# Column table split in two, x and four weight units stored contiguously, one group of products moved

**Profiler page.** One profiled execution on the slowest core, in us unless ns is written; L12 is line 12 of the kernel. 1 busy time (PEld: TensorE's weight loads), 2 busy tenths in 40 slices (PEclk: granted clock), 3 DMA queues, 4 the chain that ended last, 5 costly groups with the idle time before them and its releaser, 6 DMA issues.

```text
span 326.3 us, 4675 instructions; the slowest of 8 cores (323.5 to 326.3 us)
## 1 busy us (share of the span) xinstructions
PE 303.5 (93%) x1883; PEld 159.3 (49%) x1883; DVE 144.7 (44%) x346; ACT 114.9 (35%) x244; POOL 48.2 (15%) x71
## 2 busy tenths in 40 slices
PE   8999999999999998999999999999999999975673
PEld 3588888855435566555463423384733333221110
DVE  0847988996998836766562310132201101100001
ACT  1683438058987263053016532142302122000001
POOL 0000000000130389898500000000000000000000
PEclk9799999999999999999999999999999999999999
DMA  7999999999999999999999999999999999999971
GB/s 183 262 318 343 337 325 333 336 375 264 306 359 316 334 318 334 343 338 336 336 346 332 338 327 331 338 331 334 334 335 338 341 334 339 335 336 341 309 240 41
DMA packets 16010, 103.66 MB, mean 318 GB/s; under 512 B 1906, under 2 KB 2418, under 8 KB 4340
## 3 DMA queue, kind: packets, MB, share of 16 engines
q1 hardware_dynamic: 14976, 101.36, 93.2%
q10 hardware_dynamic: 1012, 2.00, 2.4%
HBM read 103.09 MB, written 0.26 MB: 317 GB/s over the span
## 4 chain that ended last, share of the span: by engine, by line
PE 71%; DMA 20%; DVE 5%; ACT 1%; issue 1%; SPq 1%; ACTq 0%; DVEq 0%
PE ps L370 25%; DMA ring<-wall 18%; PE ps L406 5%; PE ps L403 5%; PE ps L411 5%; PE ps L493 4%; PE ps L363 4%; DMA cols<-cols_d 2%; PE ps L501 2%; PE ps L538 2%; PE ps L848 2%; PE ps L870 2%; PE ps L822 2%; PE ps L855 2%; PE ps L723 1%; PE ps L530 1%
## 5 line engine op out<-in xcount | busy, mean ns | idle before, releaser
L370 PE MATMUL ps<-ring,h_last 128*64 128x512 f32 x128 | 31.6, 602 | 0.0
L370 PE MATMUL ps<-ring,lhs 128*64 128x512 f32 x120 | 27.4, 596 | 0.4 <-DVE lhs L1601 0.4
L403 PE MATMUL ps<-x_hi,w_hi 128*128 128x512 f32 x64 | 27.0, 421 | 0.3 <-ACT x_hi L964 0.3
L370 PE MATMUL ps<-ring,buf 128*64 128x512 f32 x88 | 20.8, 601 | 6.8 <-DMA ring<-wall 6.8
L406 PE MATMUL ps<-x_lo,w_hi 128*128 128x512 f32 x64 | 25.7, 401 | 0.3 <-DVE x_lo L1243 0.3
L956 POOL TENSOR_TENSOR a_conv<-tap_tmp,a_conv 128x256 f32<-128x256 f32 x30 | 23.1, 770 | 2.4
L954 POOL TENSOR_TENSOR tap_tmp<-a_feat,cols 128x256 f32<-128x256 f32 x31 | 20.6, 666 | 17.0 <-DVEq L1398 14.7
L1652 DVE TENSOR_TENSOR lhs<-ps,rows 128x512 f32<-128x512 f32 x1 | 0.7, 691 | 43.0 <-ACT rstd L1215 43.0
L1286 DVE SCALAR_TENSOR_TENSOR buf<-buf,cols 128x509 f32<-128x509 f32 (+2 forms) x24 | 18.0, 750 | 0.9
L411 PE MATMUL ps<-x_hi,w_lo 128*128 128x512 f32 x64 | 16.1, 394 | 0.0
L370 PEld LDWEIGHTS ps<-ring,buf 128*64 128x64 f32 x88 | 5.8, 136 | 20.9 <-issue 11.6
(11 more groups left out here) (311 smaller groups left out, 512.3 us busy)
## 6 DMA issues: line engine op xcount, KB each, us to landing
ring<-wall SPq DMA_DIRECT2D x62, 1024.0 KB, 22.5
buf<-wall SPq DMA_DIRECT2D x20, 1024.0 KB, 28.2
late_ring<-wall SPq DMA_DIRECT2D x6, 1024.0 KB, 27.9
ring<-wall SPq DMA_DIRECT2D x6, 512.0 KB, 25.9
buf<-x_t SPq DMA_DIRECT2D x4, 512.0 KB, 9.9
mem_buf<-wall SPq DMA_DIRECT2D x2, 1024.0 KB, 12.8
mem_buf<-mem_d ACTq DMA_DIRECT2D x1, 1024.0 KB, 11.6
buf<-wall SPq DMA_DIRECT2D x2, 512.0 KB, 27.9
```

The lines of the kernel that those rows point to most:

```text
L370: ins = t.matmul(ps[e * 64:e * 64 + 64, bank, :], left, w[:, e * HALF:(e + 1) * HALF], start=first, stop=last)
L403: t.matmul(ps[:, n % HEADS, :], w, x_hi[:, k, :], start=k == 0, stop=False)
```

**Timings so far.**

- time, median of 3 runs: 328.18 us (327.8 to 328.63)
- profiled execution: its own time / span of its slowest core: 328.12 / 326.3 us
- spans of the eight cores: 323.5 to 326.3 us
- bytes read, mean rate over the span: 103.09 MB, 317 GB/s
- busy share: TensorE, VectorE, ScalarE, GpSimd: 93%, 44%, 35%, 15%
- TensorE's waits for DMA ring<-wall and buf<-wall from 172 us on (line 370): 6.8 and 5.1 us
- ScalarE's first `x_hi` begins: 9.06 us, released by the transfer of cols

**Computes.**

```python
def rmsnorm(x, g, eps=1e-6):
    xf = x.astype(jnp.float32)
    y = xf * lax.rsqrt(jnp.mean(xf * xf, axis=-1, keepdims=True) + eps)
    return (y * g.astype(jnp.float32)).astype(x.dtype)

def hybrid_mixer(h, w_in, ...):
    z = h @ w_in              # conv, q, k, v, gates, beta and decay, gMLP, pool
    ...
    u, vg = jnp.split(jax.nn.gelu(gm_in, approximate=False), 2, axis=-1)
    vg = layernorm(vg, gm_ln_g, gm_ln_b)
    vc = vg.reshape(B, S // GM_CHUNK, GM_CHUNK, GM_GROUPS, GM_W // GM_GROUPS)
    ws = gm_ws * jnp.tril(jnp.ones((GM_CHUNK, GM_CHUNK), gm_ws.dtype))
    mixed = jnp.einsum('gts,bnsgc->bntgc', ws, vc) + gm_bs.T[:, :, None]
    c = u * mixed.reshape(B, S, GM_W)
    ...
    return merged @ w_out

x = x + hybrid_mixer(rmsnorm(x, norm_mix), w_in, ...)
x = x + memory_cross_attention(rmsnorm(x, norm_xa), mem, norm_mem, xa_wq, xa_wkv, xa_wo)
x = x + squared_relu_mlp(rmsnorm(x, norm_mlp), mlp_w1, mlp_w2)
return rmsnorm(x, norm_f)
```

**Modification.** It does four things. (1) The eight columns of `norm_mix` are loaded alone on ScalarE's queue (32 bytes per partition); the other 282 columns and the constants are one table, loaded on SyncE's queue where `const` was, 5,488 bytes per partition, and what uses the other columns early now waits for it (`eps6` on ScalarE; `wbd` on VectorE, moved behind three splits of weights). (2) Each piece of x is contiguous in memory. (3) Each half of unit 0 and of the last three units is contiguous in memory; the rows of 4 KB that reach a partition stay as they are. (4) On TensorE, `mix` goes behind `gate_c` slab 4 and the first products of the second level.

```diff
--- before.py
+++ after.py
@@ -140,7 +140,7 @@
 NCONST = _at
 
 
-def trunk(nc, wall, x_t, x_own, mem_d, cols_d, rows_d, const_d, ws_d, pool_w_d, norm_f_d, out):
+def trunk(nc, wall, x_t, x_own, mem_d, norm_mix_d, rows_d, table_d, ws_d, pool_w_d, norm_f_d, out):
     with ExitStack() as ctx:
         def sb(name, shape):
             return ctx.enter_context(nc.sbuf_tensor(name, shape, F32))
@@ -152,9 +152,9 @@
         buf = sb("buf", [P, 7, 4 * T])
         h_last = sb("h_last", [P, KT, P])
         rstd = sb("rstd", [P, T])
-        cols = sb("cols", [P, NCOLS])
+        table = sb("table", [P, NCOLS + NCONST])
+        cols, const = table[:, 0:NCOLS], table[:, NCOLS:NCOLS + NCONST]
         rows = sb("rows", [P, NROWS])
-        const = sb("const", [P, NCONST])
         ones = sb("ones", [P, P])
         small = sb("small", [P, 20, 16])
         resid, norm_f = rows[:, 8:8 + HALF], rows[:, 8 + HALF:8 + D]
@@ -303,12 +303,16 @@
         @block.sync
         def _(sp):
 
+            def half_unit(u, e):
+
+                return wall[u][e * 64:e * 64 + 64, :].rearrange("q (r d) -> (q r) d", r=2)
+
             for n, (first, after) in enumerate(X_PARTS):
-                sp.dma_start(xin[:, first:after, :], x_t[:, first:after, :]).then_inc(slice_in[n], 16)
+                sp.dma_start(xin[:, first:after, :], x_t[n].rearrange("p (k t) -> p k t", t=T)).then_inc(slice_in[n], 16)
                 if n == 0:
-                    sp.dma_start(ring[:, 0, 0:D], wall[0][:, 0:D]).then_inc(part_in, 16)
+                    sp.dma_start(ring[:, 0, 0:D], half_unit(0, 0)).then_inc(part_in, 16)
                 elif n == 3:
-                    sp.dma_start(ring[:, 0, D:2 * D], wall[0][:, D:2 * D]).then_inc(raw_in[0], 16)
+                    sp.dma_start(ring[:, 0, D:2 * D], half_unit(0, 1)).then_inc(raw_in[0], 16)
 
             lent_free = [None, None, None, (unit_done, end("kv")), (s["v_t"], HEADS), (s["lv_t"], 2 * HEADS),
                          (s["lv_p"], 2 * HEADS), (s["s_mm"], 2 * (NC - 1)),
@@ -324,10 +328,10 @@
                 if u < NU - LATE:
                     sp.dma_start(places[place], wall[u]).then_inc(raw_in[place], 16)
                 else:
-                    sp.dma_start(places[place][:, 0:D], wall[u][:, 0:D]).then_inc(slice_in[u - (NU - LATE)], 16)
-                    sp.dma_start(places[place][:, D:2 * D], wall[u][:, D:2 * D]).then_inc(raw_in[place], 16)
+                    sp.dma_start(places[place][:, 0:D], half_unit(u, 0)).then_inc(slice_in[u - (NU - LATE)], 16)
+                    sp.dma_start(places[place][:, D:2 * D], half_unit(u, 1)).then_inc(raw_in[place], 16)
                 if u == 1:
-                    sp.dma_start(const[:, :], const_d).then_inc(s["const_in"], 16)
+                    sp.dma_start(table[:, KT:NCOLS + NCONST], table_d).then_inc(s["const_in"], 16)
             sp.wait_ge(s["y_out"], 1)
             sp.dma_start(piece(out, 0), piece(merged, 0)).then_inc(s["out_sent"], 16)
             sp.wait_ge(s["out_sent"], 32)
@@ -682,10 +686,9 @@
             level_corrections(0, 32)
             pool_weights()
             quarters_back()
-            gate_c([3])
+            gate_c([3, 4])
+            level_products(1, 64)
             mix()
-            level_products(1, 64)
-            gate_c([4])
             q_features()
             gate_c([5])
             level_corrections(1, 64)
@@ -976,7 +979,7 @@
                 copy(x_hi[:, k, :], xin[:, k, :], "x_hi", col("norm_mix", k))
 
             act.dma_start(row_src, rows_d[8:NROWS].unsqueeze(0)).then_inc(s["late_in"], 16)
-            act.dma_start(cols[:, :], cols_d).then_inc(s["cols_in"], 16)
+            act.dma_start(cols[:, 0:KT], norm_mix_d).then_inc(s["cols_in"], 16)
             act.wait_ge(s["ones_ready"], 1)
             a.activation(soft[:, 15:16], ones[:, 0:1], ACT.Sqrt)
             act.wait_ge(s["cols_in"], 16)
@@ -994,6 +997,7 @@
             high(3)
             high(4)
             act.wait_ge(s["small_mm"], NTH["ms_mm"])
+            act.wait_ge(s["const_in"], 16)
             a.activation(tok_rstd, ps[:, 7, 0:NC], ACT.Sqrt, bias=col("eps6"), scale=1.0 / D).then_inc(s["ms_root"], 1)
             high(5)
             for k in range(KT):
@@ -1257,9 +1261,6 @@
             for k in range(2, KT):
                 x_low(k)
             low(1)
-            gain = cols[:, COLS["norm_mix"]:COLS["norm_mix"] + KT].unsqueeze(2)
-            v.tensor_tensor(wbd[:, :, :], cols[:, COLS["wbd"]:COLS["wbd"] + 8 * KT].rearrange("p (k e) -> p k e", k=KT),
-                            gain.to_broadcast([P, KT, 8]), ALU.mult).then_inc(s["wbd_ready"], 1)
             dve.wait_ge(s["x_squared"], 2)
             done(v.tensor_tensor(x_sq[:, 0:4, :], x_sq[:, 0:4, :], x_sq[:, 4:8, :], ALU.add))
             done(v.tensor_tensor(x_sq[:, 0:2, :], x_sq[:, 0:2, :], x_sq[:, 2:4, :], ALU.add))
@@ -1267,6 +1268,10 @@
             low(2)
             low(3)
             low(4)
+            dve.wait_ge(s["const_in"], 16)
+            gain = cols[:, COLS["norm_mix"]:COLS["norm_mix"] + KT].unsqueeze(2)
+            v.tensor_tensor(wbd[:, :, :], cols[:, COLS["wbd"]:COLS["wbd"] + 8 * KT].rearrange("p (k e) -> p k e", k=KT),
+                            gain.to_broadcast([P, KT, 8]), ALU.mult).then_inc(s["wbd_ready"], 1)
             dve.wait_ge(s["ms_root"], 1)
             v.reciprocal(tok_rstd, tok_rstd).then_inc(s["ms_ready"], 1)
             dve.wait_ge(s["small_mm"], NTH["rstd_mm"])
@@ -1681,7 +1686,11 @@
     ]
     parts += [rows_of(w1[:, n * D:(n + 1) * D]) for n in range(FFN // D)]
     parts.append(rows_of(w2))
-    return np.concatenate(parts, 0).reshape(NU, 2, P, D).transpose(0, 2, 1, 3).reshape(NU, P, 2 * D)
+    units = np.concatenate(parts, 0).reshape(NU, 2, P, D)
+    wall = units.transpose(0, 2, 1, 3).reshape(NU, P, 2 * D).copy()
+    for u in [0] + list(range(NU - LATE, NU)):
+        wall[u] = units[u].reshape(P, 2 * D)
+    return wall
 
 
 def _cols(a):
@@ -1741,17 +1750,17 @@
         bias = np.concatenate([gm_bs[:, at:at + OWN].T, np.zeros((P - OWN, 4), f32)], 0)
         window = padded[core * OWN:core * OWN + T]
         own = {
-            "x_t": window.T.reshape(KT, P, T).transpose(1, 0, 2),
+            "x_t": window.T.reshape(KT // 2, 2, P, T).transpose(0, 2, 1, 3).reshape(KT // 2, P, 2 * T),
             "x_own": halves(window[T - OWN:]),
             "ws_d": ws.reshape(P, 4 * OWN),
-            "const_d": _constants(core),
-            "cols_d": np.concatenate([
-                _cols(ar(norm_mix)[0]), _cols(ar(norm_mem)[0]), _cols(ar(norm_xa)[0]), _cols(ar(norm_mlp)[0]),
+            "norm_mix_d": _cols(ar(norm_mix)[0]),
+            "table_d": np.concatenate([
+                _cols(ar(norm_mem)[0]), _cols(ar(norm_xa)[0]), _cols(ar(norm_mlp)[0]),
                 ar(conv_a_w)[0].reshape(TAPS, 4, P).transpose(2, 1, 0).reshape(P, 4 * TAPS), _cols(ar(conv_a_b)[0]),
                 _cols(ar(ln_a_g)[0]), _cols(ar(ln_a_b)[0]),
                 ar(dn_conv_w)[0].reshape(4, 12, P).transpose(2, 1, 0).reshape(P, 48), _cols(ar(pool_scale)[0]),
                 np.full((P, 1), 1e-6, f32), np.full((P, 1), 1e-5, f32), bias,
-                w_in[:, bd:bd + 8].reshape(KT, P, 8).transpose(1, 0, 2).reshape(P, KT * 8)], 1),
+                w_in[:, bd:bd + 8].reshape(KT, P, 8).transpose(1, 0, 2).reshape(P, KT * 8), _constants(core)], 1).astype(f32),
         }
         in_maps.append({n: np.ascontiguousarray(a) for n, a in {**shared, **own}.items()})
     nc = bacc.Bacc("TRN2", target_bir_lowering=False, num_devices=1, dynamic_dma_scratch_size=1024)
```

**Effect.** New time over old: 0.9936, so faster.

The changed kernel took 325.67 us (median of 20 runs, 324.8 to 328.74), the kernel before, beside it, 328.43 us. The ratio is 0.9936, 95% interval 0.9914 to 0.9958: faster by 0.6%.

The account below looks back on a forecast made before the run. The prediction took the kernel to be bound by its transfers where it ends. It summed 328.2 - 0.8 (column table's small packets) - 0.7 (contiguous rows) = 326.7 us and forecast 326.8 us, range 324.9 to 328.6.

Parts of the forecast that it names:

- the 1.5 us in the sum: The whole predicted saving, 0.8 us from the column table's small packets and 0.7 us from contiguous rows, taken off 328.2 us.
- the column table: From 4 to 8 us: its small packets take 1.4 us of all engines, 0.4 us inside the larger table; saves 0.8 us.
- moving mix: Mix products' 1.51 us wait for VectorE disappears, but 160 us ahead of the transfer-bound end, so it gains nothing.
- Work taken off TensorE is given back as longer stops: Near the end: TensorE already stops 11.9 us for weights, so only shortening the stream of transfers moves the end.
- The 0.2 us allowed for the 128 small packets: Start of the kernel: allowance for 128 packets of 32 bytes that remain, reducing the column table's 1.0 us to 0.8 us.
- Contiguous rows: Pieces of x and the four units: adjacent rows win back a quarter of the rate gap over 6 MB, 0.7 us.
- The way to the other side: Last transfers, 316 to 318 us: uneven engine load lengthens the ragged tail about 1.5 us, giving 329.0 us; slower 0.12.

**Why the time came out as it did, and what the prediction had right and wrong.**

The forecast was 326.8 us, 0.4% faster; 325.67 us were measured, ratio 0.9936 (0.9914 to 0.9958). The direction was right and the time lies in the stated range (324.9 to 328.6), but in part by luck: 0.8 of the 1.5 us in the sum came from the column table, which alone gave no gain, and moving mix, put at nothing, alone gave 0.37%.

**The main cause.** Two parts of the change make most of the gain, the contiguous x and first weight unit and the moved mix products. Each takes away an event that makes a core late, on only some cores and in only some executions, and the time is that of the slowest of eight. At the start, with rows of 4 KB at a pitch of 8 or 16 KB, the two cores of a pair (0 and 1, 2 and 3, ...) had uneven rates: the pieces of x and the first half unit came at 170 to 315 GB/s (windows from 4 to 12 us, over all profiles without the new layout) and the first weights could be used at 7.1 to 11.5 us in the kernel before; contiguous, at 239 to 287 GB/s, and at 8.0 to 8.9 us in the changed kernel. Near 128 us TensorE idled 1.5 to 1.9 us for VectorE before the mix products, in a stretch of small products where the granted clock falls to 0.50 on some cores, and on 15 of 32 profiled cores it then stayed there for 6.8 to 17.1 us; with mix moved or the idle time filled it did so on 1 of 32, and on six others it was back after 3.4 us. With x and unit 0 contiguous alone the kernel took 326.62 us against 327.38 (ratio 0.9967, 0.9941 to 0.9993); with mix moved alone 326.53 us (0.9963, 0.9939 to 0.9987); with both 325.75 against 327.15 us (0.9952, 0.9931 to 0.9974). In 32 executions of the kernel before, cores with a mean clock under 0.98 (59 of 256) had a mean span of 325.2 us and those at 0.99 or more 321.6 us; in the whole change 1% of them were under 0.98.

How much of the gain lies in the slowest core alone can be read from the spans. With x and unit 0 contiguous alone the mean span of all eight cores fell by 0.7 us and with mix moved alone by 0.6 us; the distance from that mean to the slowest core fell from 2.5 to 2.1 us in both. So more than half of each gain is in the average core. And a low clock is not the whole of what makes a core the slowest: in the kernel before, the slowest core had a mean clock under 0.98 in 27 of 54 executions. In its profile the slowest core, 4, had its first weights at 8.57 us and no fall around mix; it was late by its last transfers (DMA share 0.72, 0.27 and 0.10 from 314 to 320 us, against 0.40, 0.08 and 0.00 on core 0, which ended 2.8 us earlier).

**"Work taken off TensorE is given back as longer stops, and only what shortens the stream of transfers moves the end."** This is the step that failed. The stream waits for places that TensorE frees: in the kernel before, the transfer after the one to `mem_buf` was issued at 70.25 us on core 0 and at 75.11 us on core 7, in both where a product of TensorE ended its wait, and the first conv product began at 64.67 and 69.54 us. The DMA engines stay busy on core 4, whose windows the forecast read (share 1.00 at 150 to 200 us), and not on a core that has fallen behind: core 7 before, with its first weights at 11.54 us and the clock at 0.52 to 0.63 until 20 us, had a DMA share of 0.90 and 280 GB/s from 66 to 84 us; a core with the clock at half from 131 to 149 us (mix in its old place, only the tables changed) had shares of 0.83 from 128 to 145 us and 0.93 from 160 to 200 us. Cores with such idle time ended later on average (324.4 against 322.7 us for the start, 324.1 against 322.5 us for mix); that it can't be won back at the end fits this, and no run tests it alone. Nor did the stops for weights grow when mix alone was moved: in one profile each, from 172 us on, they came to 7.2 to 8.7 us on the eight cores, against 6.9 to 11.9 us before.

**Moving the mix products: nothing, because they sit 160 us ahead of the transfer-bound end.** Wrong: alone it was worth 0.37%. With mix left in place and the idle time filled with unused products, the long stretches at half clock vanish all the same (1% of cores' executions under 0.98 against 12%) and the ratio is 0.9982 (0.9963 to 1.0001), so part of the gain is likely the clock's, though this interval touches no gain at all. In the traces near 128 us the length of a fall went, in the main, with what followed it: where eight dense products followed, the clock was back after 3.4 us on six cores (and after 13.7 us on one), where small products followed, with or without a wait, after 6.8 to 17.1 us. What makes the clock fall no run shows.

**The column table's small packets: 0.8 us.** Wrong. They went (the queue's share of the DMA engines from 4 to 8 us fell from 35.5% to 2.0%), and the tables alone gave a ratio of 1.0005 (0.9977 to 1.0033). The 35.5% was read from one core; on core 0 of the same execution the table's 0.15 MB took 12.7%. The 0.2 us allowed for the 128 small packets that stay was too much (2.0% of 4 us is 0.08 us), but that is not where the sum failed. Nor did the eight columns of the norm's gain come much sooner: on core 4, which the forecast read, the first split of x began at 8.50 us instead of 9.06, still released by that transfer.

**Contiguous rows: 0.7 us.** That there is a gain was right, its size within the error (0.33% = 1.1 us at the start, and 0.1%, not to be told from zero, at the end), but probably not the reason. The forecast counted a higher mean rate. It is higher (267 against 249 GB/s at the start, 339 against 322.5 from 296 to 308 us), yet at the end this gave nothing measurable. At the start the evenness is the larger change, and the latest core had its first weights at 8.8 us instead of 11.5; no run separates evenness from the mean rate. Before, core 0 had 300 and core 1 170 GB/s from 4 to 12 us, and the sums of the four pairs were 470 to 496; with contiguous rows cores 0 and 1 had 269 and 266. That the cores of a pair take rate from each other is my reading of these sums; no run loads one core of a pair alone.

**The way to the other side: last transfers that end ragged, 1.5 us more.** Such ends exist with and without the change: in the profiled execution after, a last transfer held core 6 for 2.95 us with the DMA share at 0.07, and that core ended at 326.1 us while the others ended at 321.9 to 323.4.

Not settled: whether the tables and the last units add the remaining 0.1 to 0.2%, how mix's gain divides between the clock and the 1.5 us, and by what path the late start of a core reaches its end.

**What to carry to other kernels.**

Where the metric is the slowest of several cores, look at the clock and the windows of every core, not of the one that the page shows: part of the gain can sit in what happens to one core in some executions. "The transfers are saturated, so the compute engine's waits are free" fitted core 4 here (share 1.00 from 150 to 200 us) and not core 7 before (0.90 from 66 to 84 us); check the DMA share in every stretch of the core that is furthest behind. A short wait amid small products can stand beside a longer stretch at half clock (here waits of 1.5 to 2.1 us, and 6.8 to 17.1 us at 0.50 that began in or behind them, on nine of 32 cores); it is worth trying dense work in it, though here that alone gained 0.18% with an interval that reaches zero.

**What the runs showed of the hardware that was not expected.**

- Rows of 4 KB at a pitch of 8 or 16 KB against the same rows contiguous: the mean rate changes by 5 to 7%, but the split between two neighbouring cores goes from as uneven as 170 against 300 GB/s to even (269 and 266). The DMA share was 0.93 and 0.96 on the uneven two, 0.98 and 1.00 on the even two: it hardly shows it; the rate does.
- With mix moved, the granted clock of core 3 fell to half at about 124.6 us (0.50 until 128.0 us) though TensorE had been busy for 3.96 of the 4.5 us before, mostly on products of 32x32, 128x64 and 64x64; on cores 2, 4, 6 and 7 of the same execution, with the same order of work, it did not fall there (1.00 from 118 to 130 us).
